# Rotation tables of an SSM scan, generated in two parts, with one part issued two units ahead

## The edit

`emit_tab` is split in three: `emit_tab1a` (the two ACT operations that round the angle), `emit_tab1b` (the DVE operation that subtracts) and `emit_tab2` (the four ACT operations with the sines). In unit `ui`, `emit_tab2(ui + 1)` and `emit_tab1a(ui + 2)` stand where the whole table stood, and `emit_tab1b(ui + 2)` stands behind the carry copy and ahead of `u1`, `u2`. The buffer `ty` becomes two buffers.

```diff
-            ty = ar.f32([128, TC]); tkf = ar.f32([128, TC])
+            tys = [ar.f32([128, TC]) for _ in range(2)]; tkf = ar.f32([128, TC])
...
-                def emit_tab(ui):
+                def emit_tab1a(ui):
...
+                    k.act(tkf[:, 0:n], iota[:, cols], AF.Identity, ["iota", "thS", "magc"], ["tkf"], scale=thS[:, g:g + 1], bias=magc[:, 0:1])
+                    k.act(tkf[:, 0:n], tkf[:, 0:n], AF.Identity, ["tkf", "magc"], ["tkf"], bias=magc[:, 1:2])
+
+                def emit_tab1b(ui):
...
+                    tyb = tys[ui % 2]
+                    k.stt(tyb[:, 0:n], iota[:, cols], thS[:, g:g + 1], tkf[:, 0:n], ALU.mult, ALU.subtract, ["iota", "thS", "tkf"], ["ty%d" % (ui % 2)])
+
+                def emit_tab2(ui):
...
+                    k.act(SIN[tb][:, 0:n], tyb[:, 0:n], AF.Sin, ["ty%d" % tb], [tk], scale=TWO_PI)
+                    k.act(th_[:, 0:n], tyb[:, 0:n], AF.Sin, ["ty%d" % tb], ["th_"], scale=math.pi)
                     k.act(th_[:, 0:n], th_[:, 0:n], AF.Square, ["th_"], ["th_"])
                     k.act(COS[tb][:, 0:n], th_[:, 0:n], AF.Identity, ["th_", "onec"], [tk], scale=-2.0, bias=onec)
 
-                emit_tab(0)
-                for ui in range(len(sunits)):
+                NS = len(sunits)
+                emit_tab1a(0); emit_tab1b(0); emit_tab2(0)
+                emit_tab1a(1); emit_tab1b(1)
+                for ui in range(NS):
...
-                    if ui + 1 < len(sunits):
-                        emit_tab(ui + 1)
+                    if ui + 1 < NS:
+                        emit_tab2(ui + 1)
+                    if ui + 2 < NS:
+                        emit_tab1a(ui + 2)
                     k.tt("dve", w1[:, 0:n], ps[b1][:, 0:n], COS[tb][:, 0:n], ALU.mult, [psk[b1], tk], [wk1])
...
                     k.copy("dve", carr[:, g:g + 1], zz[:, n - 1:n], [zk], ["carr"])
+                    if ui + 2 < NS:
+                        emit_tab1b(ui + 2)
                     if outp:
                         ub = g % 2
                         k.tt("dve", u1[ub][:, 0:n], zz[:, 0:n], COS[tb][:, 0:n], ALU.mult, [zk, tk], ["u1%d" % ub])
```

More of the change, by code:

```diff
@@ L577, in emit_tab @@
                     cols = slice(p0_, p0_ + n)
+                    k.act(tkf[:, 0:n], iota[:, cols], AF.Identity, ["iota", "thS", "magc"], ["tkf"], scale=thS[:, g:g + 1], bias=magc[:, 0:1])
+                    k.act(tkf[:, 0:n], tkf[:, 0:n], AF.Identity, ["tkf", "magc"], ["tkf"], bias=magc[:, 1:2])
+                def emit_tab1b(ui):
+                    tc, g = sunits[ui]
+                    n, p0_ = dims(tc)
+                    cols = slice(p0_, p0_ + n)
+                    tyb = tys[ui % 2]
+                    k.stt(tyb[:, 0:n], iota[:, cols], thS[:, g:g + 1], tkf[:, 0:n], ALU.mult, ALU.subtract, ["iota", "thS", "tkf"], ["ty%d" % (ui % 2)])
+                def emit_tab2(ui):
+                    tc, g = sunits[ui]
+                    n, p0_ = dims(tc)
                     tb = ui % 2
                     tk = "tab%d" % tb
[L580 to L584, removed]
+                    tyb = tys[tb]
+                    k.act(SIN[tb][:, 0:n], tyb[:, 0:n], AF.Sin, ["ty%d" % tb], [tk], scale=TWO_PI)
+                    k.act(th_[:, 0:n], tyb[:, 0:n], AF.Sin, ["ty%d" % tb], ["th_"], scale=math.pi)
                     k.act(th_[:, 0:n], th_[:, 0:n], AF.Square, ["th_"], ["th_"])
                     k.act(COS[tb][:, 0:n], th_[:, 0:n], AF.Identity, ["th_", "onec"], [tk], scale=-2.0, bias=onec)
-                emit_tab(0)
-                for ui in range(len(sunits)):
+                NS = len(sunits)
+                emit_tab1a(0); emit_tab1b(0); emit_tab2(0)
+                emit_tab1a(1); emit_tab1b(1)
+                for ui in range(NS):
                     tc, g = sunits[ui]
```

## The program it belongs to

```python
a_bar = jnp.exp(lam * dt)
b_bar = ((a_bar - 1.0) / lam)[..., None] * b
bu = jnp.einsum('gpc,blgc->blgp', b_bar, uf.astype(jnp.complex64))
_, states = lax.associative_scan(combine, (a_elems, bu), axis=1)   # s = a*s + bu
y = jnp.einsum('gcp,blgp->blgc', c, states).real.reshape(B, L, SSM_WIDTH)
y = y + d_skip.astype(jnp.float32) * u.astype(jnp.float32)
...
glu = jax.nn.gelu(y_s, approximate=False) @ w_glu[l]
```

## Where the time went without the edit

| what | value |
|---|---|
| median of 2 runs | 11908.16 us |
| profiled execution, its own time | 11932.87 us |
| span of its slowest core (core 3) | 11931.3 us |
| DVE busy | 6767.4 us (57%) |
| PE busy | 6452.6 us (54%) |
| ACT busy | 5619.2 us (47%) |
| POOL busy | 881.7 us (7%) |
| scans (L610) | 576, 684.7 us busy, 865.3 us of idle DVE ahead of them, ended by POOL |
| ACT table loads | 629, 807.0 us busy, mean 1283 ns |

### Its profile

One profiled execution on the slowest core, in us unless ns is written; L12 is line 12 of the kernel. 1 busy time (PEld: TensorE's weight loads), 2 busy tenths in 40 slices (PEclk: granted clock), 3 DMA queues, 4 the chain that ended last, 5 costly groups with the idle time before them and its releaser, 6 DMA issues.

```text
span 11931.3 us, 97621 instructions; the slowest of 8 cores (11818.1 to 11931.3 us)
## 1 busy us (share of the span) xinstructions
PE 6452.6 (54%) x26104; PEld 2630.4 (22%) x26104; DVE 6767.4 (57%) x9879; ACT 5619.2 (47%) x8528; POOL 881.7 (7%) x881
## 2 busy tenths in 40 slices
PE   4681225662226742236732246377777654677777
PEld 2330002320003310012310012133333222233333
DVE  3316653226643236643146611699999504999999
ACT  1246650257640356720466611266666411566666
POOL 0002110002110001200011210000000010000000
PEclk8755557655557555566555567688888777888888
DMA  3100002000012000021000054333333343334342
GB/s 74 26 2 2 2 15 61 13 3 1 2 36 49 5 2 2 0 50 39 2 2 2 1 95 77 56 79 78 78 78 78 88 88 71 60 76 83 77 79 64
DMA packets 71415, 505.94 MB, mean 42 GB/s; under 512 B 11616, under 2 KB 38624, under 8 KB 39008
## 3 DMA queue, kind: packets, MB, share of 16 engines
q0 software_dynamic: 37968, 452.08, 20.1%
q1 hardware_dynamic: 32912, 47.61, 1.3%
HBM read 939.15 MB, written 12.58 MB: 80 GB/s over the span
## 4 chain that ended last, share of the span: by engine, by line
DVE 35%; PE 34%; issue 12%; ACT 8%; POOL 5%; DMA 5%; DVEq 1%; another core or an unknown queue 1%; ACTq 0%; SPq 0%; POOLq 0%
PE bank L204 33%; DVE arena L220 18%; ACT arena L217 6%; DVE arena L229 6%; POOL arena L220 5%; DVE arena L610 5%; DVE arena L238 3%; DMA arena<-w_glu 2%; DMA arena<-hT 1%; PE bank L207 1%; ACT L217 1%; DVEq L130 1%; DVE arena L224 1%; DVE arena L235 1%
## 5 line engine op out<-in xcount | busy, mean ns | idle before, releaser
L204 PE MATMUL bank<-arena 128*128 128x512 bf16 (+4 forms) x24496 | 6314.3, 411 | 4439.6 <-DVE arena L220 2793.7
L217 ACT ACTIVATE arena<-arena 128x512 f32<-128x512 f32 (+5 forms) x5872 | 3643.5, 668 | 2672.0 <-DVE arena L220 1318.7
L204 PEld LDWEIGHTS bank<-arena 128*128 128x128 bf16 (+1 forms) x24496 | 2523.9, 112 | 8096.1 <-issue 6624.5
L220 DVE TENSOR_TENSOR arena<-bank,arena 128x512 f32<-128x512 f32 (+4 forms) x2928 | 1839.2, 652 | 1866.2 <-PE bank L204 1584.9
L220 DVE TENSOR_TENSOR arena<-arena 128x2048 f32<-128x2048 f32 (+7 forms) x1503 | 1683.1, 1131 | 1191.8 <-ACT arena L217 1110.0
L229 DVE SCALAR_TENSOR_TENSOR arena<-arena 128x512 bf16<-128x512 f32 (+4 forms) x2864 | 1900.9, 717 | 239.3 <-ACT arena L217 167.2
L610 DVE TENSOR_TENSOR_SCAN arena<-arena 128x512 f32<-128x512 f32 (+1 forms) x576 | 684.7, 1189 | 865.3 <-POOL arena L220 865.3
L220 POOL TENSOR_TENSOR arena<-arena 128x512 f32<-128x512 f32 (+2 forms) x640 | 754.5, 1179 | 4958.5 <-DVE arena L220 2984.7
L217 ACT ACT_TABLE_LOAD x629 | 807.0, 1283 | 611.0 <-DVE arena L220 244.3
L233 ACT ACTIVATE arena<-bank 128x512 bf16<-128x512 bf16 (+3 forms) x408 | 241.5, 592 | 1762.7 <-PE bank L207 1632.0
L217 ACT ACTIVATE arena<-bank 128x512 bf16<-128x512 f32 x1024 | 608.0, 597 | 759.7 <-PE bank L204 759.5
(11 more groups left out here) (30 smaller groups left out, 302.8 us busy)
## 6 DMA issues: line engine op xcount, KB each, us to landing
arena<-ut POOLq DMA_DIRECT2D x64, 2048.0 KB, 12.9
arena<-vv POOLq DMA_DIRECT2D x64, 2048.0 KB, 13.5
arena<-hT POOLq DMA_DIRECT2D x44, 1536.0 KB, 11.6
arena<-w_gate POOLq DMA_DIRECT2D x16, 2048.0 KB, 26.2
arena<-w_a POOLq DMA_DIRECT2D x4, 4096.0 KB, 32.2
arena<-w_glu POOLq DMA_DIRECT2D x16, 1024.0 KB, 21.5
arena<-w_out POOLq DMA_DIRECT2D x8, 2048.0 KB, 15.4
arena<-w_q POOLq DMA_DIRECT2D x8, 2048.0 KB, 14.9
```

The lines of the kernel that those rows point to most:

```text
L204: self.fw.op("pe", lambda e: e.matmul(out, lhsT=lhsT, rhs=rhs, start=start, stop=stop), r, w, inc)
L217: self.fw.op("act", lambda e: e.activation(out=out, in_=in_, func=func, **kw), r, w)
L220: self.fw.op(eng, lambda e: e.tensor_tensor(out=out, in0=in0, in1=in1, op=op), r, w)
```

## On the chip

Slower: a run takes 0.67% more time than it did.

| | median, us | runs (lowest to highest, us) | ratio to before, 95% interval |
|---|---|---|---|
| before | 11919.36 | 28 (11861.02 to 12010.49) | |
| changed | 11991.73 | 29 (11932.17 to 12078.17) | 1.0067, 1.0046 to 1.0087 |

The change makes the kernel slower by 0.67%: 11919.36 x 0.0067 is 80 us, with 55 to 104 us in the interval. (The ratio on record is not the quotient of the two medians, which differ by 72 us; the same holds for the ratios of the experiments.) Single runs of one kernel spread by more than that, so the cause is read from the traces of the one stage, whose eight tiles agree within 0.9 us.

The account below looks back on a forecast made before the run. The prediction took DVE to set the pace where the change acts. About 11 us a tile, 90 us in 8 tiles, on 11908 gave 11998 us; it predicted 11995 us, with 8 chances in 10 for 11940 to 12025.

Parts of the forecast that it names:

- Nothing moves in the 48 units without output: In a tile's 48 units without output, DVE and ACT run the same sequence before and after, so no time changes.
- 0.67 us in each wide output unit (512 columns), 0.3 in each narrow one (128): Output units, table operation ahead of `u1`, `u2`: 0.67 us more in 14 wide, some 0.3 in 6 or 7 narrow.
- PE's queue is why it counts: Output units: the matmuls still wait for `u2`, so DVE idles the whole 1.27 us from `u2` to the next `w1`.
- The ends of chunks 6 and 7 come out even: Behind the Gelu, a 3.62 us wait goes and some 3 us returns; each boundary even within half a microsecond.
- The second buffer removes no wait: The second `ty` buffer only removes a wait that ACT's own order already implies, so it changes no time.
- The sum: Whole kernel: about 11 us a tile, 90 us in 8 tiles, 11908 + 90 is 11998 us, 0.75% more.

## Review

### Why the prediction was right

The main cause of the measured loss is the place of one DVE operation. The subtraction of the rounded angle (the table operation) used to run between `u2`, the product that the second C matmul reads, and the next `w1`, which reads the next B matmul; DVE had to wait for PE there anyway. The change puts it ahead of `u1` and `u2`. In a wide output unit the next `w1` starts 1.27 us after `u2` before the change and 1.26 us after it; 0.67 us of that were filled before, none now, and the unit grows from 6.88 to 7.59 us. With this operation alone put back behind the C matmuls, a tile takes 383.85 us instead of 399.10, and the kernel 0.9956 of the time before (0.9932 to 0.9981).

- **Nothing moves in the 48 units without output.** The prediction said that their order is the same on every engine. Held, to 0.34 us a tile: 248.26 us before, 248.60 after; the experiments scatter from 248.41 to 248.56.
- **0.67 us in each wide output unit (512 columns), 0.3 in each narrow one (128).** Held: 0.71 and 0.30. The few hundredths above 0.67 are in the step from the carry copy: `u1` used to start before the copy had ended (1260.71 after a copy from 1260.64 to 1260.79), whereas the table operation starts 0.11 us after the copy does.
- **PE's queue is why it counts.** The argument was that the B matmuls of the next unit stand behind the C matmuls, which wait for `u2`. With the B matmuls emitted first and nothing else changed, a wide unit fell from 7.59 to 6.36 us. The Trainium skill, in "TensorE: Matmul & The Clock Gate", section "Step-by-step: what each phase is for", says that matmuls stay in program order and only weight loads are pulled ahead. The trace agrees: the B matmuls, whose inputs had long been there, ran only behind the C matmuls, after PE had idled 5.54 us for DVE in a wide unit of the changed kernel.
- **The ends of chunks 6 and 7 come out even.** The prediction had the wait of 3.62 us behind the Gelu go and one of some 3 us come a unit later, as the next sines stand behind the Gelu and two table loads. Held in the main: the new wait is 3.30 us at chunk 6 and 3.79 at chunk 7, and the boundaries went from 18.39 to 18.90 us and from 12.98 to 13.16, the first at the edge of the half microsecond that was allowed. The even sum hides two effects. Rounding ahead of the Gelu gains 4.02 us a tile by itself (387.87 to 383.85, with the table operation put back); at the boundaries the early place of the table operation takes 4.73 us away again.
- **The second buffer removes no wait.** Held: alone it left a tile at 387.90 us (387.87 before).
- **The sum.** About 11 us a tile were forecast, 90 in eight; the traces have 11.23 and 90, the ratio gives 80 us, with 55 to 104 in the interval. The total fits better than its terms. The forecast had some 9.4 us in 14 wide units and 2 in 6 or 7 narrow ones, and nothing elsewhere. The scans show 8.66 us in the 13 wide intervals, 1.54 in the 6 narrow ones, 0.69 at the ends of chunks 6 and 7, and 0.34 in the units without output. That the two errors of about 1 us cancel is luck. So is part of the fit of the median, 11991.73 us against 11995: the forecast added 87 us to 11908, and the medians differ by 72 from 11919.36.

What it left out is a second ring: with the table operation ahead of `u1` and `u2`, the sines wait for `u2`, which reads the buffer that they overwrite, and the next table operation waits for ACT. The ring stays hidden at 6.36 us under the unit's 7.59, and shows once PE's queue is out of the way: with the B matmuls emitted first the changed kernel takes 379.33 us a tile and the kernel before 376.14. In a wide unit the rows give 0.12 us of that to the ring; no run takes the ring out by itself.

The timeline of DVE in the changed kernel, at the end of chunk 6 and (last row) of chunk 7, shows where the wait went:

```profile
1267.33 0.75 DVE L229 SCALAR_TENSOR_TENSOR arena<-arena,bank 128x512 f32<-128x512 bf16 x1 [0.84 <-PE bank L204]
1267.99 1.28 DVE L220 TENSOR_TENSOR arena<-bank,arena 128x512 f32<-128x512 f32 x2
...
1275.70 0.75 DVE L229 SCALAR_TENSOR_TENSOR arena<-arena 128x512 f32<-128x512 f32 x1 [3.30 <-ACT arena L217]
...
1337.24 0.35 DVE L229 SCALAR_TENSOR_TENSOR arena<-arena 128x128 f32<-128x128 f32 x1 [3.79 <-ACT arena L217]
```

and that of ACT at the end of chunk 6 what DVE waited for:

```profile
1268.15 1.28 ACT L217 ACT_TABLE_LOAD   x1 [5.30 <-DVE arena L229]
1269.45 0.63 ACT L217 ACTIVATE arena<-arena 128x512 bf16<-128x512 f32 x1
1270.10 1.28 ACT L217 ACT_TABLE_LOAD   x1
1271.39 4.21 ACT L217 ACTIVATE arena<-arena 128x512 f32<-128x512 f32 x6
```

Between the end of `ysf` and the table operation ACT does a load, the Gelu, a load, four operations of the sines and the two of the rounding. From the end of `ysf` (1268.08) to the end of the rounding (1275.60) that is 7.52 us; it was counted as 7.5.

### What to carry to other kernels

Before an instruction is moved "earlier" in an in-order queue, look at what it runs beside. If it fills a time in which its engine waits for another anyway, it is free there. Ahead of the instruction that the other engine waits for it is not: here it cost its whole 0.67 us. The wait itself was the thing to remove: the matmuls whose inputs were ready stood behind matmuls whose inputs were not, and emitting them first took the kernel before to 0.9926 of its time (0.9899 to 0.9952), with no operation made faster.

A change of several parts can hide a gain: here the reordering on ACT was worth 4 us a tile, and the DVE operation that was moved with it took 15. Count the parts one by one in the stage where they act, since the granted clock of other stages moves the whole span by as much: 0.63 or 0.66 in one stretch between two SSM stages was 16 us, and three such stretches, with 0.61 to 0.63 against 0.66, made 72.

### What was not expected of the hardware

A switch of ACT's tables, between two activations that wait for nothing else, cost only its load. In the rows of ACT above, the Gelu ends at 1270.08 us, the load of the sine tables starts at 1270.10 and takes 1.28, and the next activation starts at 1271.39: 1.31 us for the switch. At the end of chunk 7 it is 1.32 us (1333.54 to 1334.86). The Trainium skill, in "ScalarE: Activation LUTs", section "What ACT_TABLE_LOAD costs", states about 1283 ns for the load, which the trace confirms (mean 1283 ns of 629), and a further 1380 ns of drain, about 2.66 us in total. The drain does not show here.
